# Gate products threaded through a gated delta rule: a third raw buffer, copies a level later, and expert sums signalled one by one

### What does this kernel compute?

```python
def gdn_scan(q, k, v, g, beta, s0):           # per direction, 8 heads, chunks
    ...
    a = jnp.where(strict, jnp.einsum('bhnid,bhnjd->bhnij', kb, k) * decay, 0.0)
    t = lax.linalg.triangular_solve(a + eye, jnp.broadcast_to(eye, a.shape), left_side=True, lower=True)
    ...
def token_mixing(h, lw, li, ctx):
    ...
    (..., m_g) = jnp.split(h @ lw['w_in'], cuts, axis=-1)      # m_g: three branches x 1024 gate columns
    ...
    gates = jax.nn.sigmoid(m_g.reshape(B, L, N_BRANCH, D_MODEL))
    m = jnp.sum(gates * merged, axis=2) @ lw['w_out']
def trunk_layer(x, cond, lw, li, ctx):
    ...
    x = x + g1 * m
    h = rmsnorm(x, lw['norm2']) * (1 + sc2) + sh2
    x = x + g2 * peer_ffn(h, ...)              # sums over single-neuron experts
```

### What was edited?

The gate weights get a third raw (and low) buffer, and a load is issued when the block three before it is done. ScalarE's copy of a block that ends in a level, and the rounding of the block two behind it, move to the next level and the one after that. Four of the 192 steps run in the first unit's preparation, two after each group's key products, and so every block ends four steps earlier in the order of the units. The low pieces are dealt out otherwise: 4, 0, 0, 2, 2, 0, 4 at the seven levels and 4 after them, where it was 2 at each of levels 1 to 4 and 8 after the last. The two new states of the prompt share one buffer, since the third raw buffer takes the place of one. In the expert stage each of the four sums signals for itself; VectorE scales the four, and the additions to the residual are split between VectorE and GpSimd.

```diff
--- before.py
+++ after.py
@@ -207,7 +207,7 @@
 
 
         pools = [[ctx.enter_context(nc.semaphore(f"stage{n}_{k}")) for k in range(size)]
-                 for n, size in enumerate((60, 40, 40))]
+                 for n, size in enumerate((64, 40, 40))]
         assert all([x.num for x in pool] == list(range(pool[0].num, pool[0].num + len(pool))) for pool in pools)
 
         got = [ctx.enter_context(nc.semaphore(f"row_gathered{n}")) for n in range(7)]
@@ -1338,8 +1338,10 @@
                     dve.wait_ge(s["states"], 32)
                     dve.wait_ge(s["weighted"], 1)
 
-        FRAW = [SPARE, UP[:, 0:D]]
-        FLOW = [rounded_view("gate_weights_low0", spare_at, D), rounded_view("gate_weights_low1", big_at + 4 * HALF, D)]
+        FRAW = [SPARE, UP[:, 0:D], BIG[:, 16 * TOK + D:16 * TOK + 2 * D]]
+        FLOW = [rounded_view("gate_weights_low0", spare_at, D), rounded_view("gate_weights_low1", big_at + 4 * HALF, D),
+                rounded_view("gate_weights_low2", big_at + 4 * (16 * TOK + D), D)]
+        FSLOTS = len(FRAW)
         FHIGH = [rounded_view(f"gate_weights_high{x}", big_at + 4 * (HALF + (x + 1) * 3 * D), D) for x in range(2)]
         FKEPT = BIG[:, 16 * TOK + 2 * (G_HEADS + 1) * G_DV:16 * TOK + 2 * (G_HEADS + 1) * G_DV + 2 * TOK]\
             .rearrange("p (b n) -> p b n", b=2)
@@ -1355,7 +1357,7 @@
 
             s = signals("chain squares mean root mg gb dec gram pair expd lv xdone xcopy ydone updated"
                         " turned tcopy ks r un u out kd snew state supd stored tail gram_keys pair_keys"
-                        " fill_loaded0 fill_loaded1 fill_high fill_low fill_done fill_kept fill_stored0 fill_stored1")
+                        " fill_loaded0 fill_loaded1 fill_loaded2 fill_high fill_low fill_done fill_kept fill_stored0 fill_stored1")
             BUF = RING.rearrange("p (b h n) -> p b h n", b=16, h=4)
             MTS = [[BUF[:, 4 * par + hg] for hg in range(2)] for par in range(2)]
             QDS = [[BUF[:, 4 * par + 2 + hg] for hg in range(2)] for par in range(2)]
@@ -1399,6 +1401,7 @@
             ended = sorted(last.values())
 
 
+            FIRST_STEPS = 4
             LEVEL_STEPS = (4, 2, 2, 2, 2, 2, 2)
             TAIL_STEPS = (2, 2, 2, 2, 4, 4)
             per_unit = sum(LEVEL_STEPS) + sum(TAIL_STEPS)
@@ -1407,25 +1410,31 @@
             def blocks_ending(v, point):
 
                 steps = LEVEL_STEPS + TAIL_STEPS
-                end = v * per_unit + sum(steps[:point + 1])
-                return range((end - steps[point]) // KT, end // KT)
+                end = FIRST_STEPS + v * per_unit + sum(steps[:point + 1])
+                return range(min(end - steps[point], FBLOCKS * KT) // KT, min(end, FBLOCKS * KT) // KT)
+
+            assert not any(len(blocks_ending(0, n)) for n in (LAST - 1, LAST))
 
             with nc.Block(no_gpsimd_drain=True) as block:
                 @block.sync
                 def _(sp):
+                    def load_block(m):
+
+                        if m < FBLOCKS:
+                            sp.dma_start(FRAW[m % FSLOTS], gate_block(l, m)).then_inc(s[f"fill_loaded{m % FSLOTS}"], 16)
+
                     sp.sem_inc(s["fill_loaded0"], 16)
-                    for m in range(1, FBLOCKS + 2):
-                        if m < FBLOCKS:
-                            if m >= 2:
-                                sp.wait_ge(s["fill_done"], m - 1)
-                            sp.dma_start(FRAW[m % 2], gate_block(l, m)).then_inc(s[f"fill_loaded{m % 2}"], 16)
-                        if m >= 2:
-                            sp.wait_ge(s["fill_kept"], m - 1)
-                            sp.dma_start(gate_cols[m - 2], FKEPT[:, m % 2, :]).then_inc(s[f"fill_stored{m % 2}"], 16)
-                        v, at = divmod(m - 6, per_unit // KT)
+                    load_block(1)
+                    load_block(2)
+                    for m in range(FBLOCKS):
+                        sp.wait_ge(s["fill_done"], m + 1)
+                        load_block(m + FSLOTS)
+                        sp.wait_ge(s["fill_kept"], m + 1)
+                        sp.dma_start(gate_cols[m], FKEPT[:, m % 2, :]).then_inc(s[f"fill_stored{m % 2}"], 16)
+                        v, at = divmod(m - 3, per_unit // KT)
                         if at == 0 and 0 <= v < 2:
                             sp.wait_ge(s["snew"], 2 * v + 2)
-                            sp.dma_start(O["new_state_gdn"][0, l, GUNITS[v][1]].rearrange("h k v -> k h v"), ZST[v])\
+                            sp.dma_start(O["new_state_gdn"][0, l, GUNITS[v][1]].rearrange("h k v -> k h v"), ZST)\
                                 .then_inc(s["stored"], 16)
                     sp.wait_ge(s["stored"], 32)
                     for b in range(2):
@@ -1451,15 +1460,16 @@
                                 return
                             cols = slice(q * D // 4, (q + 1) * D // 4)
                             pool.wait_ge(s["fill_high"], m + 1)
-                            nc.gpsimd.tensor_tensor(FLOW[m % 2][:, cols], FRAW[m % 2][:, cols],
+                            nc.gpsimd.tensor_tensor(FLOW[m % FSLOTS][:, cols], FRAW[m % FSLOTS][:, cols],
                                                     FHIGH[m % 2][:, cols].bitcast(F32), ALU.subtract)\
                                 .then_inc(s["fill_low"], 1)
                             pieces[0] += 1
 
                     scaled_mask(0, 0)
                     scaled_mask(0, 1)
+                    low_pieces(2)
                     scaled_mask(1, 0)
-                    low_pieces(4)
+                    low_pieces(2)
                     for v, (t, d) in enumerate(GUNITS):
                         for n in range(LEVELS):
                             for hg in range(2):
@@ -1480,12 +1490,11 @@
                                         .then_inc(s["lv"], 1)
                             if v + 1 < U and n == 1:
                                 scaled_mask(v + 1, 1)
-                            if n in (1, 2, 3, 4):
-                                low_pieces(2)
+                            low_pieces((4, 0, 0, 2, 2, 0, 4)[n])
                         if v + 2 < U:
                             pool.wait_ge(s["lv"], lev(v, LAST, 0))
                             scaled_mask(v + 2, 0)
-                        low_pieces(8)
+                        low_pieces(4)
 
                 @block.tensor
                 def _(pe):
@@ -1516,7 +1525,7 @@
 
                     def fill(steps):
 
-                        for _ in range(steps):
+                        for _ in range(min(steps, FBLOCKS * KT - filled[0])):
                             m, k = divmod(filled[0], KT)
                             if k == 0 and m:
                                 pe.wait_ge(s["fill_kept"], m)
@@ -1525,7 +1534,7 @@
                             out, cols = PS[7][:, 0:TOK], slice(k * P, (k + 1) * P)
                             nc.tensor.matmul(out, FHIGH[m % 2][:, cols], HTH[:, k, :], start=(k == 0), stop=False)
                             nc.tensor.matmul(out, FHIGH[m % 2][:, cols], HTL[:, k, :], start=False, stop=False)
-                            mm = nc.tensor.matmul(out, FLOW[m % 2][:, cols], HTH[:, k, :], start=False, stop=(k == KT - 1))
+                            mm = nc.tensor.matmul(out, FLOW[m % FSLOTS][:, cols], HTH[:, k, :], start=False, stop=(k == KT - 1))
                             if k == KT - 1:
                                 mm.then_inc(s["fill_done"], 1)
                             filled[0] += 1
@@ -1561,6 +1570,7 @@
                     for hg in range(2):
                         sums(0, hg)
                         key_grams(0, hg)
+                        fill(FIRST_STEPS // 2)
                         query_grams(0, hg)
                     for v, (t, d) in enumerate(GUNITS):
                         ts_ = slice(t * P, (t + 1) * P)
@@ -1649,17 +1659,24 @@
                     def fill_high(m):
 
                         if m < FBLOCKS:
-                            act.wait_ge(s[f"fill_loaded{m % 2}"], 16 * (m // 2 + 1))
-                            nc.scalar.activation(FHIGH[m % 2], FRAW[m % 2], ACT.Copy).then_inc(s["fill_high"], 1)
-
-                    def fill_ends(v, point):
-
-                        for m in blocks_ending(v, point):
-                            act.wait_ge(s["fill_done"], m + 1)
                             if m >= 2:
-                                act.wait_ge(s[f"fill_stored{m % 2}"], 16 * (m // 2))
-                            nc.scalar.activation(FKEPT[:, m % 2, :], PS[7][:, 0:TOK], ACT.Copy).then_inc(s["fill_kept"], 1)
-                            fill_high(m + 2)
+                                act.wait_ge(s["fill_done"], m - 1)
+                            act.wait_ge(s[f"fill_loaded{m % FSLOTS}"], 16 * (m // FSLOTS + 1))
+                            nc.scalar.activation(FHIGH[m % 2], FRAW[m % FSLOTS], ACT.Copy).then_inc(s["fill_high"], 1)
+
+                    def keep(m):
+
```

(69 more changed lines are left out.)

### What does the profiler show before the change?

How to read it: one execution, slowest core, us unless ns; L and a number is a source line. 1 busy time by engine, 2 the same in 40 slices (tenths; PEclk the granted TensorE clock), 3 DMA queues, 4 the chain that set the end, 5 groups by cost and what they waited for, 6 DMA issues and landing times. The chain is left out here.

```text
span 4495.7 us, 62373 instructions
## 1 busy us (share of the span) xinstructions
PE 3880.3 (86%) x21144; PEld 3302.5 (73%) x21144; DVE 2788.9 (62%) x5880; ACT 1543.5 (34%) x3122; POOL 1682.6 (37%) x1456
## 2 busy tenths in 40 slices
PE   5787878889799979999957869688897998799998
PEld 3565867778788868888635648577786887688876
DVE  3235754554378876669932357545543898776798
ACT  2335332324321372224423353323233214622244
POOL 2351534544334204345422505345443332133453
PEclk8899978999899999999978999799998999999999
DMA  6333311114339739999753333111153396499997
GB/s 214 118 131 105 124 39 44 51 52 171 117 109 349 268 131 358 353 360 367 299 198 123 122 117 112 39 44 57 52 180 109 138 348 242 161 359 354 359 370 273
DMA packets 334638, 844.71 MB, mean 188 GB/s; under 512 B 30636, under 2 KB 122876, under 8 KB 331772
## 3 DMA queue, kind: packets, MB, share of 16 engines
q1 hardware_dynamic: 258324, 555.91, 35.1%
q0 software_dynamic: 73728, 268.47, 15.9%
q10 hardware_dynamic: 2304, 16.78, 0.9%
HBM read 803.73 MB, written 37.32 MB: 187 GB/s over the span
## 5 line engine op out<-in xcount | busy, mean ns | idle before, releaser
L2312 PE MATMUL bank<-work,weight_ring 128*128 128x256 f32 x4096 | 905.1, 379 | 1.6 <-ACT gates_z L2412 1.6
L2312 PEld LDWEIGHTS bank<-work,weight_ring 128*128 128x128 f32 x4096 | 777.7, 190 | 110.8 <-issue 1.9
L298 POOL TENSOR_TENSOR weight_ring_low<-weight_ring,weights_high 128x512 fp32r<-128x512 f32 x384 | 513.1, 1340 | 764.2 <-ACT weights_high L269 763.7
L269 ACT ACTIVATE weights_high<-weight_ring 128x512 fp32r<-128x512 f32 x384 | 240.0, 631 | 514.7 <-PE bank L323 274.0
L2328 PE MATMUL bank<-expert_low,expert_gates_split 128*128 128x512 f32 x1024 | 401.2, 392 | 0.0
L322 PE MATMUL bank<-weights_high,h_features_high 128*128 128x512 f32 x672 | 268.4, 399 | 37.9 <-POOL weight_ring_low L298 24.7
L2390 ACT ACTIVATE expert_high<-weight_ring 128x1024 fp32r<-128x1024 f32 x128 | 134.5, 1052 | 387.4 <-DMA weight_ring<-in_peer_v_dram 378.2
L323 PE MATMUL bank<-weights_high,h_features_low 128*128 128x512 f32 x672 | 265.0, 394 | 0.0
L326 PE MATMUL bank<-weight_ring_low,h_features_high 128*128 128x512 f32 x672 | 264.9, 394 | 0.0
L2584 DVE TENSOR_TENSOR expert_gates_split<-work,expert_gates_split 128x256 fp32r<-128x256 f32 x256 | 108.8, 425 | 243.6 <-ACT expert_gates_split L2398 239.3
L339 PE MATMUL bank<-h_features_high,weights_high 128*128 128x384 f32 x640 | 219.6, 343 | 20.2 <-POOL weight_ring_low L298 10.1
(11 more groups left out here) (433 smaller groups left out, 9240.4 us busy)
## 6 DMA issues: line engine op xcount, KB each, us to landing
weight_ring<-in_peer_u_columns_dram SPq DMA_DIRECT2D x256, 512.0 KB, 6.4
weight_ring<-in_peer_v_dram SPq DMA_DIRECT2D x256, 512.0 KB, 6.0
weight_ring<-in_w_in_dram SPq DMA_DIRECT2D x160, 512.0 KB, 5.3
weight_ring<-in_w_mod_dram SPq DMA_DIRECT2D x32, 1024.0 KB, 5.3
weight_ring<-in_branch_blocks_dram SPq DMA_DIRECT2D x48, 512.0 KB, 3.7
weight_ring<-in_w_mod_dram SPq DMA_DIRECT2D x32, 512.0 KB, 6.2
weight_ring<-in_peer_wq_dram SPq DMA_DIRECT2D x32, 512.0 KB, 5.4
merged<-gate_matrix_rest SPq DMA_DIRECT2D x32, 512.0 KB, 9.3
```

The costliest lines, as they stand in the source:

```text
L269: nc.scalar.activation(WH[:, k % HIGHS, :], RW[:, j, k, :], ACT.Copy).then_inc(s["high"], 1)
L298: ops.tensor_tensor(RWL[:, j, k, :], RW[:, j, k, :], WH[:, k % HIGHS, :].bitcast(F32), ALU.subtract)\
L2312: mm = nc.tensor.matmul(PS[4 + p % 2][:, b * DENSE:(b + 1) * DENSE], UR[:, q % RB, k * P:(k + 1) * P], HTF[:, k, :], start=(k == 0), stop= ...
```

### How fast was the old version?

| what | value |
|---|---|
| time, median of 3 | 4495.28 us (4492.65 to 4495.36) |
| the profiled execution's own time, its span | 4497.48 us, 4495.7 us |
| TensorE matmuls busy, weight loads busy | 3880.3 us (86%), 3302.5 us (73%) |
| VectorE, ScalarE, GpSimd busy | 2788.9 (62%), 1543.5 (34%), 1682.6 us (37%) |
| mean granted TensorE clock, as a share of full speed | 0.935 |
| first layer, the delta rule's first gate matmul | 685.68 us from the start |

### What was predicted before the run?

In the delta rule's stage TensorE was taken as nearly always busy, its level chain broken once per unit. Gains 70 - 28 + 4 + 2 + 7, about 55 us, kept as 48: 4447 us, 8 times in 10 between 4420 and 4477.

### Did it help?

Run time went down by 2.3%.

| what | before | after |
|---|---|---|
| time, median | 4495.32 us (4492.65 to 4499.06, 4 runs) | 4392.30 us (4389.20 to 4394.41, 4 runs) |
| ratio, 95% interval | | 0.9769 (0.9758 to 0.9780) |
| span of the profiled execution | 4495.7 us | 4388.7 us |
| mean granted TensorE clock | 0.935 | 0.943 |
| first layer: first level-0 product to the next stage's first matmul | 687.3 to 1043.7, 356.4 us | 685.9 to 991.2, 305.3 us |

The kernel became 103 us (2.3%) faster, twice what was forecast. In the two traces, whose spans differ by 107.0 us, 51.1 and 45.0 us of that lie in the two delta rule stages, measured as in the table's last rows. The units' preparation before them stayed the same (19.35 and 19.43 us in the first layer), 1.5 us came ahead of the first stage, and the rest lies behind the stages.

A forecast was written before the change was run, and what follows sets the result against it.

The forecast's parts named there:

- the charge for GpSimd's pieces: Delta rule stage: four low pieces on GpSimd between masks of levels 0 and 1 cost 2.3 us x 12, about 28 us.
- the reserve: Last step of the sum: about 55 us cut to 48, since some idle time would show up in another wait.
- The wait for the load: Delta rule level chain: removing six TensorE waits a layer, (4.3 + 1.5) x 6, gains about 35 us, 70 in both.
- The early steps: Four steps (12 matmuls, 2 us) go into idle time at half clock: 4 us gained for both layers.
- The state copies: Context units' state copies on VectorE no longer wait behind a load; TensorE had products meanwhile: 2 us gained.
- The expert sums: Each layer's end: of eight VectorE operations, one product and one GpSimd addition remain; 3.5 us less, 7 in both.

### Why was the prediction wrong?

The direction was right (93% for faster), the size was not: 48 us were forecast, 103 came, and 4392 us lies outside 4420 to 4477. The step that failed is the charge for GpSimd's pieces, and three smaller ones add to it. Of the 55 us by which the gain exceeded the forecast, some 17 are of that charge (28 against 11), 13 of the price of the waits for loads (83 against 70), 10 of waits that no term held and 7 of the reserve. These shares are estimates, worked out below, and some 8 us are left without a place.

**The main cause.** Once per unit, twelve times in all, TensorE stood still for about 4.3 us (25.9 and 26.0 us in the two layers) because ScalarE, which copies each level's first product, was waiting for a load of gate weights. The change takes this away, and the idle time costs more than itself, since the clock falls behind it. Put back alone, as extra work on ScalarE in the same place, twelve such waits (46.2 us) cost 73 us of the 103. Both means of the change do it separately: three buffers with the copies in their old place took 4404.8 us, and two buffers with the later copies 4447.2 us, or 4413.1 us once GpSimd's pieces stood behind the masks of level 1. Both kernels had the early steps and the rest of the change too, so what was separated is the third buffer from the later copies, and not either of them from everything else. In the stages themselves the idle time fell by 30 us a layer and the busy time by 21 and 15 us.

**The wait for the load: right in mechanism, too small in its second half.** The prediction read 4.3 us of idle time a unit and added 1.5 us each for the slower clock, 18 us in all. TensorE's busy time for the same products fell by 36 us in the two stages, about 32 without the matmuls that left the stretch (2 us a layer), though some of that belongs to other waits that went too. Put back alone, such waits cost 1.6 times their length, so the 51.9 us of before come to about 83 us, an estimate, where 70 were charged. The 1.5 us were read from one wait. The granted clock of the last unit of the first layer, before the change, in stretches of 3 us, shows that a wait can cost far more (each line: from and to, length, then for each engine its busy time with the number of instructions, the granted clock, where 1.00 is 2.4 GHz and 0.50 is 1.2 GHz, the DMA share and GB/s):

```profile
core 0: us, PE busy (x) PEld busy (x) DVE busy (x) ACT busy (x) POOL busy (x), PEclk, DMA share, GB/s
993.00:996.00 3.00, 0.11 (x4) 0.00 (x0) 0.00 (x0) 0.13 (x1) 0.00 (x0) 1.00 0.73 232
996.00:999.00 3.00, 1.64 (x16) 1.64 (x16) 0.48 (x2) 3.00 (x13) 2.00 (x3) 0.73 0.00 0
999.00:1002.00 3.00, 3.00 (x14) 2.46 (x14) 2.27 (x5) 1.01 (x8) 2.35 (x4) 0.50 0.00 0
1002.00:1005.00 3.00, 3.00 (x30) 2.43 (x31) 0.07 (x1) 1.59 (x3) 1.45 (x2) 0.50 0.00 0
1005.00:1008.00 3.00, 3.00 (x16) 2.76 (x14) 1.49 (x6) 0.88 (x2) 0.00 (x0) 0.50 0.00 0
1008.00:1011.00 3.00, 3.00 (x28) 2.12 (x28) 0.00 (x0) 0.98 (x2) 1.90 (x2) 0.50 0.00 0
1011.00:1014.00 3.00, 3.00 (x18) 2.88 (x17) 2.25 (x10) 0.00 (x0) 0.61 (x1) 0.50 0.02 5
1014.00:1017.00 3.00, 3.00 (x27) 3.00 (x26) 1.03 (x4) 1.29 (x3) 0.00 (x0) 0.92 0.00 0
```

Here one wait of 4.25 us (it ended at 997.36) was followed by 15 us at 0.50, that is at 1.2 GHz, with TensorE busy all the time; the unit took 62.4 us, and takes 48.9 after the change. In the second layer the wait of the same unit was as long, but about 4 us later the matmuls were fast again, and the unit took 57.0 us:

```profile
3239.25 1.14 PE L1556 MATMUL bank<-weight_ring 64*128 64x64 f32 x14 [4.14 <-ACT weight_ring L1675]
...
3244.39 1.32 PE L1556 MATMUL bank<-weight_ring 64*128 64x64 f32 x16
```

Behind the wait at 880 us it was under 5 us as well, and that unit took 59.5 us (52.0 after). So the length of a wait does not give its price. The Trainium skill, page "TensorE: Matmul & The Clock Gate", section "What's actually happening", says that the clock is gated by how busy the engine has been, and names these two levels. The stretches agree on the levels, with 0.50, 1.00, and mixtures only where the clock changes, and on the fall, which came behind 3 us with TensorE 0.11 us busy. Why it stayed at 0.50 for 15 us in the one layer, with the matmul row full, and for about 4 us in the other, no run here shows.

**The charge for GpSimd's pieces: the step that failed.** The prediction charged 28 us, 2.3 us in each of twelve units, because four low pieces now stand between the masks of level 0 and those of level 1, which had followed one another and paced the first product. That was read from the order of before as if its timing would stay. After the change TensorE waits for those masks once a layer, 2.1 us. Ahead of the fifth unit of the first layer, before the change, GpSimd stood 9.09 us until 916.82 for late rounded weights, then made pieces, and only at 919.60 the masks of level 0; TensorE waited 0.81 us for them until 920.93. After the change GpSimd's part of the same place is (L1489 masks of level 0, L1463 low pieces, L1486 masks of level 1):

```profile
884.15 1.27 POOL L1489 TENSOR_TENSOR weight_ring<-weight_ring,layer_tables 128x512 f32<-128x512 f32 x1 [2.96 <-DVEq L1837]
887.88 1.29 POOL L1489 TENSOR_TENSOR weight_ring<-weight_ring,layer_tables 128x512 f32<-128x512 f32 x1 [2.46 <-DVEq L1837]
889.13 2.81 POOL L1463 TENSOR_TENSOR gate_weights_low<-work,gate_weights_high 128x256 fp32r<-128x256 f32 x4
891.90 0.85 POOL L1486 TENSOR_TENSOR weight_ring<-weight_ring,layer_tables 128x256 f32<-128x256 f32 x1
```

The first mask of level 0 is ready at 885.4, almost 6 us ahead of the product that uses it (891.13), and the pieces run while TensorE works off gate products. Earlier loads, and so earlier rounded weights, had put GpSimd ahead by more than the 2.8 us that the pieces cost. It is not so where it has no such lead: in the first unit of the layer the charge is real. There TensorE idles 2.11 us for the masks, then runs at half speed (sixteen 64x64 products 1.97 us where the next such group took 1.32 us), and the unit gained only 3.2 us (56.9 to 53.7), the next one 8.9 us (57.2 to 48.3). By that difference the pieces cost about 6 us a layer, or 11 instead of 28 in all. This is an estimate that puts the whole difference between the two units down to the pieces; no run has the first unit without a wait of this kind. That the charge hangs on the lead was shown by taking it away: with two buffers the pieces in the same place brought 15 us of waits a layer, and moving them away made that kernel 34 us faster. With three buffers moving them made it 22 us slower, where a full charge would have made it 28 us faster.

**What was not counted.** The same late pieces had also held up the masks of level 0: TensorE waited 5.1 and 4.6 us for them in the two layers, and after the change the list of waits has none. These 9.7 us, and what the clock adds to them, belong to the gain and were in no term of the sum.

**The early steps.** 4 us were expected. The preparation took 19.35 us before and 19.43 with twelve more matmuls in it, so they are free there; at full speed they are worth 2 us of the last unit of each layer, as charged. They also move the ends of the blocks from levels 2 and 6 to levels 0 and 4. No run tested them alone.

**The state copies.** 2 us were expected because the copies of the prompt's new state no longer stand behind a load. Before the change VectorE had two waits for them in the first layer, 7.6 and 7.0 us, and after it none, but no run shows what that alone is worth.

**The expert sums.** 7 us were forecast, the traces show 3.0 us a layer, and the kernel before with this part alone was 6.7 us faster (2 to 12). This term was right.

**The reserve.** The last step, which took 7 us off the sum (55 to 48) for waits that might appear elsewhere, had the wrong sign: one new wait of 2.1 us a layer appeared, and more than that went.

What stays open: some 4 us of the 107 between the two traces lie between the two delta rule stages, beside the 3 us of the first layer's expert sums, and were not followed up.

### What carries over to other kernels?

Where one engine feeds a chain and also prepares later work, find what its preparation waits for: either more distance in its program or one more buffer takes the wait out of the chain, and it is worth trying them apart, since here each did it without the other. Before charging for work that is put ahead of something critical, ask how far ahead that engine will be after the change, not how far it is now; the same four pieces cost 15 us of waits a layer with late loads and 2 us with early ones. And count a wait of TensorE at more than its length: in this kernel a kind of wait that averaged 1.5 to 4 us cost 1.6 to 2.1 times its length by the medians, and one that averaged 1.1 us its length alone. That is an average over many waits and says little of a single one.

### What did the runs show of the hardware?

The price of idle time on TensorE, against the changed kernel. The waits are of the traces, both layers; the time is the difference of the medians (4392.3 us with the change), and in the last column that of the spans of the two traces:

| kernel | waits added | time added | per us | per us, by the spans |
|---|---|---|---|---|
| the change with extra work on ScalarE | 46.2 us in 12 | 73.4 us | 1.6 | 1.8 |
| with two buffers | 29.9 less 4.2, 25.7 us | 54.9 us | 2.1 | 2.8 |
| with the low pieces of level 0 behind the masks of level 1 | 15.4 less 4.2, 11.2 us | 21.7 us | 1.9 | 2.5 |
| with both of these | 15.6 less 4.2, 11.4 us | 20.8 us | 1.8 | 2.8 |
| with ScalarE's copies and roundings at once | 12.8 us in 12 | 12.5 us | 1.0 | 0.8 |

The two columns differ because the traced execution of most of these kernels was slower than its median, of the one with two buffers by 16 us. Both columns put every kind of wait but the last well above its own length; how far above is known only roughly.

The short waits were a surprise: a wait of 1.7 us can already go with a lower clock, and need not. These are the second to fifth units of the kernel with three buffers and the pieces behind the masks of level 1 (lines as in the table of stretches above):

```profile
738.00:788.20 50.20, 47.50 (x410) 41.98 (x408) 24.37 (x58) 14.85 (x26) 30.05 (x38) 1.00 0.22 69
788.20:844.20 56.00, 53.71 (x442) 48.34 (x441) 33.36 (x78) 17.47 (x42) 30.78 (x38) 0.94 0.20 62
844.20:897.30 53.10, 51.06 (x441) 45.69 (x440) 30.63 (x68) 15.05 (x25) 30.77 (x38) 1.00 0.17 55
897.30:953.30 56.00, 53.71 (x442) 48.31 (x440) 30.97 (x68) 13.65 (x24) 26.65 (x34) 0.94 0.18 54
```

Each has one wait for the masks of level 2: 1.7 us in the second, third and fifth unit, and 0.9 us in the fourth. The third and fifth, at a mean 0.94, took 2.9 us more than the fourth for the same work on TensorE. But the second unit had the same wait of 1.7 us as the third and stayed at 1.00. Here is that wait, and the next group of eight 128x128 products behind it (L1520), in the second and then in the third unit:

```profile
747.45 0.44 PE L1552 MATMUL bank<-triangles,weight_ring 128*128 128x128 f32 x2 [1.71 <-POOL weight_ring L1486]
...
750.20 1.16 PE L1520 MATMUL bank<-work 128*128 128x128 f32 x8
```

```profile
797.63 0.44 PE L1552 MATMUL bank<-triangles,weight_ring 128*128 128x128 f32 x2 [1.71 <-POOL weight_ring L1486]
...
801.28 2.07 PE L1520 MATMUL bank<-work 128*128 128x128 f32 x8
```

The same products came ahead of both waits, and the eight products took 1.16 us in the one and 2.07 us in the other. What decides between the two no run here shows.

The first four kernels of the table also spread more over four executions (12 to 26 us) than the changed one (5 us). But the kernel before, with its long waits, spread only 6 us, so the spread can't be put down to the waits.
